# A streaming-encoder layer with experts: when the rows of U are asked for after the first block's choice of experts

## The chip, the cores and the metric

The kernel runs on one core of a Trainium2 chip. Time is device microseconds (us) of one execution, measured on the chip; the profile is one further execution of the same program, taken by the hardware profiler. The engines are TensorE (PE; PEld is its weight load), VectorE (DVE), ScalarE (ACT), GpSimd (POOL) and SyncE (SP). Each engine works through its own list of instructions in order and waits on semaphores for the others; 16 DMA engines move data beside them.

## The reference, cut to what matters

One layer over 1024 tokens of width 1024, all float32: a projection, a gated DeltaNet branch and an attention branch with forgetting, their mix, a LayerNorm, and then PEER, a mixture of 16384 single-neuron experts. Only the last part is touched:

```python
q = (hf @ wq).reshape(t, 8, 2, 128)
scores = einsum('thpd,hpnd->thpn', q, keys)
top_s, top_i = top_k(scores, 16)                       # for each of 8 heads, two lists of 16
cand = top_s[:, :, 0, :, None] + top_s[:, :, 1, None, :]
best_s, best_pos = top_k(cand, 16)                     # 16 experts for each token and head
gate = softmax(best_s)
u = take(u_tab, expert)                                # 128 rows of U for each token
act = gelu(einsum('td,tkd->tk', h, u)) * gate
y = einsum('tk,tkd->td', act, take(v_tab, expert))     # 128 rows of V for each token
h = LayerNorm(alpha * h + y)
```

So each token needs 128 rows of U and 128 rows of V, 4 KB each: 1.07 GB in all.

## The kernel before, in words

Tokens are worked on in 4 blocks (b = 0 to 3) of 256 tokens, each of two tiles of 128. A block goes through the stages PROJECT, DELTA (DeltaNet), ATTEND, MERGE (mix, output projection `wo`, LayerNorm `ln`) and CHOOSE (the 8 heads' choice of experts). Each stage is a list of units, such as `("lev", 1, 3)`; `order()` writes all 456 units of the four blocks into one list, `UNITS`. The units of a block's CHOOSE (for each head: top, top, cand, sel) are interleaved one by one with those of the next block's PROJECT. All engines walk the same list, and after each unit, at step s, each calls its own `experts(s)`, in which the expert work that falls on that step is done.

The expert work flows behind the blocks. Its two streams are:

- U: one row for each of 128 tokens is gathered by one indirect DMA (128 x 4 KB = 524 KB) into one place of a ring of 15 places (`gather_u`, L549, on GpSimd). VectorE then multiplies it with the tokens' hidden rows and sums (a "dot", L844), which frees the place. There are 128 dots for each tile, 1024 in all; dot k belongs to tile k // 128.
- V: 128 rows of one token are gathered by one indirect DMA (`gather_v`, L561), and TensorE sums four such gathers at a time (L1145), which frees their places. There are 1024 too. Tile n's V rows can start only once its 128 dots are done, have gone through Gelu (L589, ScalarE), the product with the gates (L834, VectorE) and a transpose with a copy into a wide form (L1135 on TensorE, L592 on ScalarE).

The function `pace()` decides, when the program is built, how many dots (`DOTS[s]`) and how many V rows (`TOKS[s]`) are done by the end of each step. V follows U at a distance of a tile and 8 rows, at most 4 rows a step; U is held to at most 8 a step, and to `ready`, the number whose experts are chosen by then. Each unit has a rough cost (`SHARE`), and U's share of the rows up to a step follows the summed cost. VectorE does the dots of step s after its own part of unit s; TensorE does the V sums likewise. GpSimd has no units: it walks the same rows in the same order, U and V of a step in turns, and is held back only by the choice (a wait on `s_sel` at each 16th row of U) and by the place in the ring (the row 15 places earlier has to be used up: `place_free`). So up to 15 rows are asked for ahead of their use.

Before the change the first block's CHOOSE (steps 85 to 140) already carries dots: 120 of the first tile's 128. From `("idx", 0, 0)`, step 141, on (`n > first` in `pace()`) the rest follow evenly, up to dot 832 at the end of the unit list; what is left (192 dots and 328 V rows) follows after it, four a step.

Of the kernel before, what the change touches and what calls it, by code (L numbers as in the profile page):

```python
# [12 lines left out]
P = 128  # L13
KB = D // P
T = 256
NB = SEQ // T
# [6 lines left out]
TOPK = 16  # L23
# [43 lines left out]
def share(kind, b):  # L67
    return SHARE[kind] * (1.0 + 0.7 * b if kind == "att" else 1.0)


def pace():

    first = UNITS.index(("idx", 0, 0))
    last = UNITS.index(("idx", NB - 1, 0))
    total = sum(share(kind, b) for kind, b, i in UNITS[first + 1:last + 1])
    dots, toks = [0], [0]
    ready, run, lately = 0, 0.0, 0
    for n, (kind, b, i) in enumerate(UNITS):
        if kind == "sel":
            ready, lately = T * b + (TOPK * (i + 1) if i + 1 < PH else T), 0  # L80
        lately += 1
        if n <= first:
            want = max(0, ready - TOPK) + round(TOPK * lately / 7) if ready else 0
            want = min(want, P - 8)
        else:
            run += share(kind, b)
            want = P - 8 + round((T * (NB - 1) + 64 - P + 8) * run / total)
        dots.append(max(dots[-1], min(want, ready, dots[-1] + 8)))
    while dots[-1] < P * NT:
        dots.append(min(P * NT, dots[-1] + 4))  # L90
    dots += [P * NT] * 48
    for s in range(1, len(dots)):
        edge = P * (toks[-1] // P + 1)
        ready = dots[s] - P - LAG if dots[s] < P * NT else toks[-1] + 4
        if toks[-1] % P == 0 and dots[s - 1] < edge:
            ready = toks[-1]
        toks.append(max(toks[-1], min(ready // 4 * 4, edge, toks[-1] + 4)))
    assert toks[-1] == P * NT and toks[-5] == P * NT
    dotted = [next(s for s in range(len(dots)) if dots[s] >= P * (n + 1)) for n in range(NT)]
    begun = [next(s for s in range(len(toks)) if toks[s] > P * n) for n in range(NT)]  # L100
    summed = [next(s for s in range(len(toks)) if toks[s] >= P * (n + 1)) for n in range(NT)]
    fetch = []
    for n in range(NT):
        stored = UNITS.index(("sel", n // TT, 0)) + 1
        late = next(s for s in range(len(dots)) if dots[s] >= P * (n - 1) + 64) if n else 0
        fetch.append(max(stored, late))
    for n in range(NT):
        assert begun[n] > dotted[n] and (n == 0 or begun[n] > summed[n - 1])
        assert n < 3 or fetch[n] >= summed[n - 3] + 2
        assert fetch[n] <= next(s for s in range(len(dots)) if dots[s] > P * n)  # L110

    place, upos, vpos = 0, [], []
    for s in range(1, len(dots)):
        du, dv = dots[s] - dots[s - 1], toks[s] - toks[s - 1]
        assert du + dv <= NR
        for i in range(max(du, dv)):
            if i < du:
                upos.append(place)
                place += 1
            if i < dv:  # L120
                vpos.append(place)
                place += 1
    return dots, toks, dotted, begun, summed, fetch, upos, vpos


DOTS, TOKS, DOTTED, BEGUN, SUMMED, FETCH, UPOS, VPOS = pace()

U_AT, V_AT = {p: k for k, p in enumerate(UPOS)}, {p: k for k, p in enumerate(VPOS)}
# [1333 lines left out]
```

How the kernel before makes its waits and increments, by code:

```python
            def sm_(b, i):  # L370
                sp.wait_ge(s_proj, projected(b, "sm", 0))
                next_items(b, 0, 1)
# [1 line left out]
            def conv(b, c):  # L374
                if c < 12:
                    sp.wait_ge(s_proj, projected(b, "conv", c))
                    next_items(b, 1 + c, 1)
                if c == 3:
                    sp.wait_ge(s_rows, b + 1)
                    sp.dma_start(d_rows[:, b * T:(b + 1) * T], rows).then_inc(s_rowst, 16)
# [1 line left out]
            def z(b, i):  # L383
                sp.wait_ge(s_proj, projected(b, "z", i))
                next_items(b, 13 + 2 * i, 2)
# [1 line left out]
            def fqk(b, c):  # L387
                sp.wait_ge(s_proj, projected(b, "fqk", c))
                next_items(b, 17 + c, 1)
# [7 lines left out]
            def rT(b, i):  # L397
                sp.wait_ge(s_rowst, 16 * (b + 1))
                for j in range(2):
                    sp.wait_ge(s_mix[j], 4 * b)
                gates(TT * b)
# [1 line left out]
            def prod(b, c):  # L403
                if c == 0:
                    sp.wait_ge(s_scr, PH * b)
                    fetch("mix", 0)
                    sp.wait_ge(s_proj, PB * (b + 1))
                    fetch("mix", 1)
# [1 line left out]
            def wu(b, c):  # L410
                if c + 1 < TT:
                    sp.wait_ge(g["wu"], TT * b + c + 1)
                    gates(TT * b + c + 1)
# [11 lines left out]
            def att(b, m):  # L425
# [1 line left out]
                if m == 0:  # L427
                    sp.wait_ge(g["oT"], TT * (b + 1))
                    for j in range(2):
# [695 lines left out]
        @block.tensor  # L1126
        def _(pe):
            pe.wait_ge(s_const, 1)
```

## Time and profile before

| | us |
|---|---|
| median of 3 runs | 4340.09 (4327.88 to 4340.33) |
| the profiled execution's own time | 4341.68 |
| its span | 4339.9 |
| busy in the span: PE, DVE, POOL, PEld, ACT | 2571.1, 2407.7, 2278.3, 1544.3, 467.2 |
| HBM read over the span | 1286.17 MB, 299 GB/s with the writes |

No engine is busy for more than 59% of the span, so the shares of the whole say little: the stages are limited in different ways, and each has to be read by itself, from the windows of the trace.

### The profile page before, as it was taken

The numbers are of one execution on the slowest core, as the hardware profiler recorded it, in microseconds if no ns is written. First come the engines' busy times: TensorE is split into PE (matmuls) and PEld (weight loads), VectorE is DVE, ScalarE is ACT, GpSimd is POOL, SyncE is SP. The second block draws the span as 40 slices with busy tenths as digits, with TensorE's granted clock in tenths as the row PEclk, the third lists the DMA queues.
The fourth block names the chain that finished last, engine by engine and source line by source line (L and its number), as shares of the span: only waits on it lengthen the run. The fifth ranks groups of instructions, "written<-read, shape, count | busy, mean of one in ns | idle before, by whom it ended". The sixth has DMA issues, their size and how long they took to land.

```text
span 4339.9 us, 36161 instructions
## 1 busy us (share of the span) xinstructions
PE 2571.1 (59%) x11704; PEld 1544.3 (36%) x11704; DVE 2407.7 (55%) x5821; ACT 467.2 (11%) x922; POOL 2278.3 (52%) x2086
## 2 busy tenths in 40 slices
PE   8659755346687457666786676656694533332354
PEld 6447443233364234343463443433362210000011
DVE  3231488766545678665536887655435884444400
ACT  1121111012100010121101111111100000000000
POOL 1000123346653447666754566666663557777765
PEclk9768877667698678887797888777796766555567
DMA  4103456668997789999998899899995879999998
GB/s 155 55 28 135 178 180 243 253 207 317 345 386 303 271 296 379 364 326 364 346 412 320 332 364 391 296 337 350 342 406 213 310 273 366 373 361 370 355 377 319
DMA packets 372060, 1301.62 MB, mean 300 GB/s; under 512 B 39840, under 2 KB 70560, under 8 KB 366752
## 3 DMA queue, kind: packets, MB, share of 16 engines
q0 software_dynamic: 294912, 1073.87, 66.0%
q1 hardware_dynamic: 71200, 212.85, 13.4%
q10 hardware_dynamic: 5760, 12.59, 0.8%
q8 instruction: 95, 1.56, 0.1%
q14 instruction: 93, 0.76, 0.1%
HBM read 1286.17 MB, written 12.98 MB: 299 GB/s over the span
## 4 chain that ended last, share of the span: by engine, by line
PE 25%; DVE 24%; issue 16%; POOL 15%; DMA 8%; DVEq 6%; ACT 3%; another core or an unknown queue 2%; SPq 0%; POOLq 0%; ACTq 0%
DVE ring L844 9%; PE bank L1156 9%; POOL ring L561 9%; POOL ring L549 6%; DMA ring<-in_ev,idxT 5%; PE bank L1145 5%; PE bank L1166 4%; PE bank L1351 2%; PE bank L1318 2%; DMA ring<-in_eu,eidx 2%; DVE arena L797 1%; PE bank L1303 1%; DVEq L794 1%; DVE arena L905 1%
## 5 line engine op out<-in xcount | busy, mean ns | idle before, releaser
L549 POOL DMA_INDIRECT ring<-in_eu,eidx x1024 | 1137.8, 1111 | 1544.3 <-DVE gate L1114 874.0
L844 DVE CUSTOM_DVE_ANT_0 ring<-ring,h_cur 128x1024 f32<-128x1024 f32 x1024 | 1215.3, 1221 | 415.0 <-DMA ring<-in_eu,eidx 404.4
L561 POOL DMA_INDIRECT ring<-in_ev,idxT x1024 | 1128.8, 1102 | 494.8 <-issue 302.6
L1145 PE MATMUL bank<-ring,wide 128*32 128x512 f32 x4096 | 760.6, 874 | 912.4 <-DMA ring<-in_ev,idxT 832.9
L1156 PE MATMUL bank<-arena,wslot 128*128 128x256 f32 (+1 forms) x3904 | 915.5, 394 | 108.5 <-ACT arena L614 29.0
L1156 PEld LDWEIGHTS bank<-arena,wslot 128*128 128x128 f32 (+1 forms) x3904 | 763.1, 198 | 301.4 <-issue 158.4
L1145 PEld LDWEIGHTS bank<-ring,wide 128*32 128x32 f32 x4096 | 149.0, 140 | 1354.8 <-issue 1309.8
L1166 PE MATMUL bank<-arena 128*128 128x128 f32 x1408 | 250.3, 344 | 86.2 <-DVE arena L968 39.4
L1166 PEld LDWEIGHTS bank<-arena 128*128 128x128 f32 x1408 | 227.5, 251 | 120.0 <-issue 67.6
L1318 PE MATMUL bank<-arena 128*128 128x64 f32 x576 | 128.8, 401 | 185.9 <-ACT arena L712 175.7
L1318 PEld LDWEIGHTS bank<-arena 128*128 128x128 f32 x576 | 116.9, 303 | 205.2 <-ACT arena L712 193.9
L1044 DVE TENSOR_TENSOR arena<-arena,bank 128x256 f32<-128x256 f32 x64 | 24.1, 418 | 290.4 <-PE bank L1156 199.1
L1161 PE MATMUL bank<-ident,arena 128*128 128x128 f32 x224 | 53.0, 404 | 186.3 <-DVE arena L816 51.5
L1033 DVE RECIPROCAL arena<-arena 128x1 f32<-128x1 f32 x64 | 10.5, 163 | 226.1 <-PE bank L1318 136.3
L1303 PE MATMUL bank<-arena 64*128 64x512 f32 (+2 forms) x192 | 107.8, 681 | 20.9 <-DMA arena<-d_fv 20.9
L827 DVE SCALAR_TENSOR_TENSOR h_cur<-h_cur,bank 128x512 f32<-128x512 f32 x16 | 10.2, 681 | 194.6 <-PE bank L1145 177.9
L1196 PE MATMUL bank<-wslot,arena 128*128 128x512 f32 x256 | 115.9, 608 | 2.4 <-DMA wslot<-in_w_fv 2.4
L1161 PEld LDWEIGHTS bank<-ident,arena 128*128 128x128 f32 x224 | 39.5, 207 | 214.3 <-DVE arena L816 58.5
L1351 PE MATMUL bank<-wslot,arena 128*128 128x512 f32 x256 | 112.8, 598 | 2.9 <-issue 2.9
L704 ACT ACTIVATE arena<-arena 128x128 f32<-128x128 f32 (+3 forms) x64 | 49.6, 774 | 515.2 <-DVE arena L1028 456.6
L967 DVE TENSOR_TENSOR arena<-arena,bank 128x512 f32<-128x512 f32 x40 | 27.5, 687 | 131.6 <-PE bank L1166 89.1
L791 DVE MAX8 arena<-arena 128x8 f32<-128x128 f32 (+1 forms) x192 | 63.3, 330 | 61.8 <-ACT arena L746 42.1
(195 smaller groups left out, 2107.8 us busy)
## 6 DMA issues: line engine op xcount, KB each, us to landing
wslot<-in_w_mix SPq DMA_DIRECT2D x32, 1536.0 KB
wslot<-in_w_pq SPq DMA_DIRECT2D x64, 576.0 KB
wslot<-in_w_qkv SPq DMA_DIRECT2D x48, 512.0 KB
wslot<-in_w_fqk SPq DMA_DIRECT2D x32, 512.0 KB
wslot<-in_w_out SPq DMA_DIRECT2D x8, 2048.0 KB
ring<-in_eu,eidx POOLq DMA_INDIRECT x1024
ring<-in_ev,idxT POOLq DMA_INDIRECT x1024
arena<-in_xT SPq DMA_DIRECT2D x8, 1024.0 KB
```

The lines of the kernel that those rows point to most:

```text
L549: pool.indirect_dma_start(out=ring[:, UPOS[k] % NR, :], out_offset=None, in_=eu, in_offset=bass.IndirectOffsetOnAxis(ap=eidx[:, n % (2 * T ...
L561: pool.indirect_dma_start(out=ring[:, VPOS[k] % NR, :], out_offset=None, in_=ev, in_offset=bass.IndirectOffsetOnAxis(ap=idxT[:, n % (2 * T ...
L791: dve.max(v16[:, 0:8], vals)
L844: dve.tensor_tensor_reduce(out=row, in0=row, in1=h_cur[:, n % 3, :], scale=1.0, scalar=0.0, op0=ALU.mult, op1=ALU.add, accum_out=dots[:, n ...
L1145: last = pe.matmul(BY[k][32 * j:32 * j + 32, :], wide32[:, at:at + 32], ring[:, VPOS[4 * q + j] % NR, k * 512:(k + 1) * 512], start=(m == ...
L1156: last = pe.matmul(bank, w[:, k0 + k, :], rhs[:, k, :], start=(k == 0), stop=(k == nk - 1))
L1161: last = pe.transpose(bank[:, h * P:(h + 1) * P], src[:, h, :], ident[:, :])
L1166: last = pe.matmul(bank[:, h * P:(h + 1) * P], lhs[:, h, :], rhs[:, h, :], start=True, stop=True)
L1196: last = pe.matmul(B[4 + tt][:, :], xTs[:, k, tt * P:(tt + 1) * P], w[:, kk, :], start=(k == 0), stop=(k == KB - 1))
L1303: last = pe.matmul(B[2 * r + k0 // 512][:, 0:k1 - k0], fqS[rows_, i, qt * P:(qt + 1) * P], kh[rows_, i % 2, k0:k1], start=True, stop=True)
L1318: last = pe.matmul(B[4][:, 0:FD], pT[:, k, :], vh[:, i % 2, k, FD * j:FD * (j + 1)], start=(k == 0), stop=(k == nk - 1))
L1351: last = pe.matmul(B[4 + tt][:, :], mixT[:, k, tt * P:(tt + 1) * P], w[:, k, :], start=(k == 0), stop=(k == KB - 1))
```

## The change

In `pace()`, dots wanted up to the end of the first block's choice are 0 instead of up to 120. After it the wanted number rises at twice `RATE` (0.3628 dots for each unit of summed cost) until it meets the straight line at the simple rate, which ends at 832 dots as before. The limits of 8 a step, of `ready`, and the rule by which V follows U are as they were.

```diff
@@ -73,6 +73,7 @@
     first = UNITS.index(("idx", 0, 0))
     last = UNITS.index(("idx", NB - 1, 0))
     total = sum(share(kind, b) for kind, b, i in UNITS[first + 1:last + 1])
+    RATE = (T * (NB - 1) + 64 - P) / total
     dots, toks = [0], [0]
     ready, run, lately = 0, 0.0, 0
     for n, (kind, b, i) in enumerate(UNITS):
@@ -80,11 +81,12 @@
             ready, lately = T * b + (TOPK * (i + 1) if i + 1 < PH else T), 0
         lately += 1
         if n <= first:
-            want = max(0, ready - TOPK) + round(TOPK * lately / 7) if ready else 0
-            want = min(want, P - 8)
+            want = 0
         else:
+
             run += share(kind, b)
-            want = P - 8 + round((T * (NB - 1) + 64 - P + 8) * run / total)
+            want = min(2 * run * RATE, RATE * run + (T * (NB - 1) + 64 - RATE * total))
+            want = round(min(want, T * (NB - 1) + 64))
         dots.append(max(dots[-1], min(want, ready, dots[-1] + 8)))
```

Worked out from these formulas, the two plans are as follows. "U" are dots and "V" rows of V that fall on the steps; the times are where these steps lie in the trace of before.

| stage (steps) | us in the trace before | U, V before | U, V after |
|---|---|---|---|
| choose, block 0 (85 to 140) | 518 to 900 | 120, 0 | 0, 0 |
| delta, block 1 (142 to 163) | 900 to 1069 | 49, 32 | 97, 0 |
| attend, units 0 to 7 (164 to 171) | 1069 to 1140 | 20, 20 | 40, 0 |
| attend, units 8 to 16, ot (172 to 181) | 1140 to 1217 | 24, 24 | 47, 40 |
| mix (182 to 189) | 1217 to 1325 | 26, 24 | 52, 32 |
| wo, ln, first top (190 to 196) | 1325 to 1391 | 17, 20 | 20, 28 |
| choose, block 1, up to head 1 (197 to 205) | 1391 to 1491 | 16, 16 | 16, 36 |

From step 205 on (272 dots and 136 V rows done in both) the plans differ by at most 8 dots at any step, and from step 422 on by at most 1.

## Rows read from the trace of the kernel before

**Rows 1.** The page: costliest groups (line, engine, operation, count | busy, mean ns | idle before).

```profile
L549 POOL DMA_INDIRECT ring<-in_eu,eidx x1024 | 1137.8, 1111 | 1544.3 <-DVE gate L1114 874.0
L844 DVE CUSTOM_DVE_ANT_0 ring<-ring,h_cur 128x1024 f32<-128x1024 f32 x1024 | 1215.3, 1221 | 415.0 <-DMA ring<-in_eu,eidx 404.4
```

**Rows 2.** Windows: stretch, us; PE, PEld, DVE, ACT, POOL busy; PEclk, DMA share, GB/s.

```profile
518.00:884.00 366.00, 160.00 (x592) 122.41 (x590) 292.66 (x832) 36.77 (x71) 129.30 (x113) 0.72 0.62 223
900.00:1069.00 169.00, 103.28 (x569) 76.83 (x569) 108.20 (x205) 35.81 (x65) 98.54 (x86) 0.73 0.78 271
1069.00:1140.00 71.00, 48.10 (x172) 21.23 (x168) 37.43 (x81) 9.04 (x23) 44.67 (x42) 0.60 0.98 371
1140.00:1217.00 77.00, 53.20 (x228) 25.40 (x221) 43.22 (x95) 12.18 (x28) 49.99 (x46) 0.66 0.87 313
1217.00:1325.00 108.00, 101.53 (x490) 76.48 (x489) 39.54 (x78) 7.87 (x18) 60.75 (x59) 0.98 1.02 412
1325.00:1391.00 66.00, 51.05 (x209) 26.77 (x209) 35.77 (x72) 5.12 (x10) 26.56 (x23) 0.87 0.82 326
1391.00:1491.00 100.00, 40.25 (x190) 24.90 (x188) 74.84 (x211) 12.80 (x22) 34.77 (x32) 0.70 0.60 223
```

**Rows 3.** Waits of VectorE in 518 to 884 (us in total, times, longest), the longest.

```profile
DVE ring L844 <- DMA ring<-in_eu,eidx: 40.1, 16, 5.3
```

**Rows 4.** Window of the dots alone (L844; DVE busy, half the instructions are read-outs).

```profile
518.00:884.00 366.00, 132.93 (x224) 0.72 0.62 223
```

**Rows 5.** Timeline of VectorE: head 1's first dot, and two back to back.

```profile
587.65 1.23 DVE L844 CUSTOM_DVE_ANT_0 ring<-ring,h_cur 128x1024 f32<-128x1024 f32 x1 [4.55 <-DMA ring<-in_eu,eidx]
...
593.23 1.22 DVE L844 CUSTOM_DVE_ANT_0 ring<-ring,h_cur 128x1024 f32<-128x1024 f32 x1
...
594.38 1.22 DVE L844 CUSTOM_DVE_ANT_0 ring<-ring,h_cur 128x1024 f32<-128x1024 f32 x1
```

**Rows 6.** Timeline: from the last choice to the next block's first unit.

```profile
882.71 0.19 DVE L1114 TENSOR_TENSOR gate<-arena 128x32 f32<-128x32 f32 x1
883.69 0.38 ACT L769 ACTIVATE idxT<-bank 128x256 uint32<-128x256 f32 x1 [8.84 <-PE bank L1397]
899.94 1.23 DVE L925 TENSOR_TENSOR arena<-arena 128x1024 f32<-128x1024 f32 x1
```

**Rows 7.** Timeline of VectorE in block 1's levels (the first, one with two dots, the seventh).

```profile
932.46 0.68 DVE L968 TENSOR_TENSOR arena<-arena,bank 128x512 f32<-128x512 f32 x1
...
940.44 0.68 DVE L968 TENSOR_TENSOR arena<-arena,bank 128x512 f32<-128x512 f32 x1
...
945.78 0.68 DVE L968 TENSOR_TENSOR arena<-arena,bank 128x512 f32<-128x512 f32 x1
...
946.98 1.22 DVE L844 CUSTOM_DVE_ANT_0 ring<-ring,h_cur 128x1024 f32<-128x1024 f32 x1
...
950.51 0.69 DVE L967 TENSOR_TENSOR arena<-arena,bank 128x512 f32<-128x512 f32 x1 [1.16 <-PE bank L1166]
951.11 0.68 DVE L968 TENSOR_TENSOR arena<-arena,bank 128x512 f32<-128x512 f32 x1
...
1016.46 0.68 DVE L968 TENSOR_TENSOR arena<-arena,bank 128x512 f32<-128x512 f32 x1
...
1022.07 0.68 DVE L968 TENSOR_TENSOR arena<-arena,bank 128x512 f32<-128x512 f32 x1
```

**Rows 8.** Windows, as rows 2: mix of block 0 (no rows), attend of block 2.

```profile
366.00:439.00 73.00, 72.19 (x334) 62.81 (x332) 8.54 (x23) 6.69 (x15) 0.00 (x0) 1.00 0.44 159
1975.00:2152.00 177.00, 123.34 (x530) 65.21 (x528) 101.63 (x203) 26.95 (x64) 124.24 (x106) 0.67 0.95 355
```

**Rows 9.** Timeline of GpSimd: a gather without dots beside it, and one with.

```profile
904.77 0.94 POOL L549 DMA_INDIRECT ring<-in_eu,eidx  x1 [0.30 <-issue]
...
916.41 1.99 POOL L549 DMA_INDIRECT ring<-in_eu,eidx  x1 [0.31 <-issue]
```

**Rows 10.** Waits of VectorE in 900 to 1069 (the longest).

```profile
DVE arena L967 <- PE bank L1166: 21.1, 8, 5.7
```

## The prediction

> **What bounds the kernel now.** I read the page first: gathers of U, gathers of V and dots have 1024 instructions each, and the dots and the U gathers alone keep VectorE and GpSimd busy for 1215 and 1138 us [rows 1]. No engine is full over the span, so I went to the windows of the stages that the change touches [rows 2]. The reader is to see three kinds of stage in them.
>
> In the first block's choice (518 to 884) VectorE is busy 293 of 366 us, TensorE 160, and the DMA engines are at a share of 0.62. The list of VectorE's waits there [rows 3] has one long entry: 40.1 us, 16 times, for rows of U; all others are short. So VectorE's own list of work is the clock of this stage, and the wait is part of it: at each head GpSimd may ask for new rows only after the choice (L1114), so the first dot comes 4.55 us later [rows 5].
>
> In block 1's delta stage (900 to 1069) no engine is full. VectorE, ScalarE and TensorE hand one chain to and fro. VectorE waits for TensorE (21.1 us before L967) [rows 10] and the dots lie in these gaps [rows 7].
>
> From 1069 to 1325 the DMA engines are at 0.98, 0.87 and 1.02, with 371, 313 and 412 GB/s. In the mix stage TensorE is nearly full as well: block 0, without any row, took 73 us for seven of these eight units (10.4 us each) [rows 8]; block 1 takes 108 us for eight (13.5). There a further row costs what 524 KB take at 412 GB/s, 1.27 us.
>
> **What goes.** 112 dots lie in 518 to 884, counted by half of the 224 instructions, 132.9 us busy with read-outs [rows 4]. Back to back they come every 1.145 us (593.23 to 594.38, [rows 5]), so 112 take 128.2 us. The waits for rows go with them: 40.1. After the last choice there are 8 more dots: L1114 ends at 882.9 and the next block starts at 899.94 [rows 6], of which 17.0 go except for the 1.2 that the start needs for the transposed indices (L769 ends at 884.07). That is 128.2 + 40.1 + 15.8 = 184.1. Some of ScalarE's and TensorE's turnarounds, until now hidden behind dots, will show: I allow 1 us a head, 8 in all, which leaves **177 saved**. From below: were TensorE the next limit, its 160 us of work at a granted clock of 0.72 would need 160 of the 198 us that VectorE's list still takes, so it fits; should half of its remaining slack be unusable, about 19 more are lost. If it ran this stage at 0.50 of full speed instead of 0.72, 160 would become 230, and 32 of the saving would go. Bounds: 140 to 184.
>
> GpSimd doesn't follow the steps. It still asks for rows 0 to 14 at once when the first head is chosen, and then stands at the full ring. These 15 cost nothing beside a DMA share of 0.62, and the new stage starts with a full ring instead of a wait for rows.
>
> **What comes back, stage by stage** (the counts of rows are those of the two plans).
>
> Delta, block 1: 48 more dots, 32 fewer V rows. A level's own work is 1.8 us on VectorE (L967 starts 0.60 before L968, and the first dot 1.20 after it), and the whole round is 5.3 us (from one L968 to the next, 945.78 to 951.11) [rows 7]. With two dots 2.3 us of the round are filled, so four make 1.8 + 4.6 = 6.4, 1.1 more; three fit. Seven of the ten later levels have four: 7, of which I take 4, since TensorE loses the V sums that sit between its levels. The two first levels get 8 dots, 1.8 + 9.2 = 11.0 us against 8.0 (932.46 to 940.44) and 5.6 (1016.46 to 1022.07) [rows 7]: 8. The two prod units get 1 and 2 more, 3.4. The units wu, ws, o and og get 14 more, 16 us, and half of it falls in waits for TensorE and the state: 8. Sum 23, taken as **25**. Bounds: 0 if all falls in waits as those of [rows 10], 55 if none does (48 x 1.145).
>
> Attend, units 0 to 7: 40 rows before and after, only all of U. VectorE's 37.4 busy us [rows 2] grow by 20 dots, 22.9, to 60 of 71 us, still under the stage's length, and TensorE is rid of five V sums: **0**, bounds -3 and 8.
>
> Attend, units 8 to 16: 87 rows instead of 48. Before, 77 us x 313 GB/s = 24.1 MB; 39 rows add 20.4, so 44.5 MB. At the 412 GB/s of mix this takes 108 us, at the 371 of the units before it 120, at the 355 of block 2's attend [rows 8] 125. This is attend, so I take 371: **+43**, bounds 31 and 60. GpSimd gives a similar number: a gather takes 0.94 us and 0.30 between two, but up to 1.99 while dots run [rows 9]. With 9 rows a unit and 5.7 us of dots at about the middle (1.85 us a row) it is 3.1 rows in the dots and 5.9 x 1.24 = 7.3 us after them, 13.0 a unit against the DMA's 13.
>
> Mix: 84 rows instead of 50, 34 x 1.27 = **+43**, bounds 36 and 67 (62.3 MB at 355 GB/s are 175 us).
>
> wo, ln, first top: 11 more rows, 14 us at 412 GB/s, in a stretch at 0.82: **+10**, bounds 2 and 15.
>
> Choice of block 1 up to head 1: the 20 V rows that were behind come here, 25 us of transfer, into a stretch of 100 us at share 0.60. Most is hidden, but rows of V stand behind those U rows that wait for a choice: **+5**, bounds -5 and 15. After it the plans are alike.
>
> Sum: 25 + 0 + 43 + 43 + 10 + 5 = **126 back against 177 saved: 51 us less**. Against the profiled execution's 4341.7 this is 4291; the median shown is 1.6 lower, which I leave aside. Rows are only moved; the saving is what 120 dots cost on VectorE with their waits, the price is what they cost on DMA engines that are nearly full.
>
> The Trainium skill, on the page "DMA: Bandwidth & Descriptors", section "Where 436 GB/s comes from", says that for transfers between HBM and SBUF the memory side binds at about 358 GB/s. The trace disagrees in mix, where 412 GB/s were moved; by that rule mix and the late attend units would come out as in rival 1. The page "GPSIMD Engine Reference", quick table, says that GpSimd shares its SBUF interface with VectorE instructions that have two SBUF inputs; the doubled gather beside the dots agrees with it, and it would speak against packing dots closely.
>
> **Rivals.**
> 1. The DMA engines do not give more than some 355 GB/s to this mixture of rows, as in block 2's attend (0.95 share at 355 GB/s, [rows 8]). Then late attend is 125 to 137 us (+54), mix 175 (+67), the rest +15, with delta 25: 161 back, 16 saved, 4326. Against it: mix's 412.
> 2. The delta and attend stages hide more than I give them. Block 1's delta has 57 us of VectorE waits in seven entries, of which [rows 10] is the largest, DMA at 0.78 has room, and TensorE without V sums gets shorter. Delta +8, late attend +31, mix +36, the rest +8, early attend -3: 80 back against 180, 100 saved, 4242 to 4262.
> 3. The saved stage finds a second clock: TensorE at the low level, or ScalarE's turnarounds. Then 140 instead of 177: 14 saved, 4328. For it: a granted clock of 0.72 there. Against: the denser the matmuls, the higher the clock in these rows (0.98 with TensorE at 94% in mix).
> 4. Slower: the ring chokes. With 9 to 11 rows a step and 15 places, GpSimd can run only 1.4 to 1.7 steps ahead, instead of 2.3 in mix now. If a step's last rows aren't requested until the step before has used its own, TensorE waits for V ahead of the next unit's matmuls (it works in order, and VectorE and ScalarE wait behind it), so that transfers and matmuls stand one behind the other. Mix would be 10.4 + 1.8 for the V sum + 6 rows x 1.27 + some 5 us from request to landing (the 4.55 of [rows 5]) = 25 us a unit, +92; attend 8.5 + 4 x 1.27 + 5 = 18.6, +90; with 40 for the rest 222 back, 45 slower, 4387. It decides once the wait before L1145 for V rows is over 8 us a unit; now GpSimd is ahead of both.
>
> A fifth, that the change does not move the rows at all, fails: GpSimd cannot ask for row 15 before the dot of row 0.
>
> **How the numbers follow.** Forecast 0.50 (own range 4265 to 4322), rival 1 0.14, rival 2 0.16, rival 3 0.08, rival 4 0.12. The range of 8 in 10 runs from 4252 to 4345: beneath it half of rival 2's lower side, above it rival 4. About 0.3%, 13 us, is what a measurement of this kernel can tell from no change (4327 to 4353). Faster takes the forecast, rival 2 and half of rivals 1 and 3: 0.75. The same takes the other halves: 0.12. Slower: rival 4 and a little beside, 0.13.
>
> **What would show it.** In the profile after: the first head's choice still at 518, but the last at 705 to 715 instead of 883, with no dots between. Block 1's delta at 190 to 200 us instead of 169. Late attend at 115 to 125, mix at 145 to 160 with a DMA share near 1. From the second choice on every stage as long as before and all of it about 50 us earlier. I am wrong if the choice's DVE idle time for others than rows grows past 20 us, if delta swallows its dots (under +10) or pays them all (over +50), or if mix takes over 180.

## The result, and the profile after

| | us | ratio to before |
|---|---|---|
| before, median of 8 runs | 4338.21 (4327.88 to 4350.68) | 1 |
| changed, median of 8 runs | 4410.50 (4402.38 to 4420.61) | 1.0167 (1.0150 to 1.0184) |
| the changed kernel's profiled execution | 4392.6, span 4390.8 | |

The change makes the kernel 72 us slower, where 51 us faster was forecast. The two profiled executions lie 51 us apart, so the stages below add up to 51 and not to 72.

The page after, the same two groups as [rows 1] (line numbers are two higher in VectorE's and GpSimd's parts):

```profile
L551 POOL DMA_INDIRECT ring<-in_eu,eidx x1024 | 1153.2, 1126 | 1597.4 <-DVE gate L1116 741.9
L846 DVE CUSTOM_DVE_ANT_0 ring<-ring,h_cur 128x1024 f32<-128x1024 f32 x1024 | 1213.0, 1221 | 453.5 <-DMA ring<-in_eu,eidx 434.6
L1147 PE MATMUL bank<-ring,wide 128*32 128x512 f32 x4096 | 779.6, 896 | 1046.1 <-DMA ring<-in_ev,idxT 976.0
```

The work is the same. The third line has the news: TensorE stood 976 us for rows of V, 832.9 before. The windows of the changed kernel, the columns as in [rows 2]; the seven stretches are the stages of [rows 2] in the same order, the eighth is the whole choice of block 1, the ninth that of block 2:

```profile
517.00:711.00 194.00, 148.49 (x586) 115.02 (x585) 162.45 (x607) 36.90 (x70) 14.32 (x15) 0.90 0.45 153
713.00:915.00 202.00, 101.17 (x440) 87.56 (x440) 161.93 (x299) 34.74 (x63) 131.33 (x93) 0.64 0.72 241
915.00:1001.00 86.00, 35.28 (x94) 20.27 (x94) 60.39 (x124) 11.91 (x26) 52.59 (x42) 0.50 0.86 300
1001.00:1129.00 128.00, 65.58 (x263) 27.52 (x267) 71.67 (x144) 12.88 (x29) 99.13 (x84) 0.58 0.95 351
1129.00:1262.00 133.00, 106.81 (x512) 77.75 (x504) 64.39 (x119) 7.46 (x17) 91.34 (x78) 0.90 1.02 406
1262.00:1363.00 101.00, 67.83 (x269) 28.62 (x270) 44.96 (x87) 6.65 (x11) 62.36 (x56) 0.80 0.97 384
1363.00:1479.00 116.00, 56.04 (x269) 30.94 (x267) 75.47 (x213) 13.95 (x22) 48.19 (x44) 0.74 0.66 247
1380.00:1812.00 432.00, 241.66 (x1093) 137.72 (x1093) 288.25 (x820) 42.85 (x76) 243.29 (x222) 0.76 0.84 319
2388.00:2755.00 367.00, 222.33 (x1013) 133.21 (x1013) 275.27 (x800) 39.91 (x73) 210.39 (x193) 0.80 0.87 331
```

And the kernel before in the two last stages, which had no row ahead of the prediction:

```profile
1408.00:1785.00 377.00, 225.56 (x1013) 134.92 (x1013) 278.77 (x807) 39.76 (x74) 216.49 (x195) 0.79 0.86 326
2364.00:2690.00 326.00, 216.44 (x981) 130.30 (x981) 272.71 (x798) 42.90 (x76) 207.48 (x186) 0.81 0.95 364
```

The reader is to see two things. The first window is the forecast gain: 366 us have become 194. The last two are the loss that the forecast did not have: the choices of blocks 1 and 2 take 432 and 367 us instead of 377 and 326, at a lower DMA share than a full stage has (0.84 and 0.87), with no engine full. Where head 2 of block 1's choice ends, TensorE stands 26.94 us for rows of V behind a gate at which GpSimd stands 33.14 us; these lines are shown further down.

How far the changed kernel is behind (+) or ahead (-) at marks that both have (the last gate L1114/L1116 of a head, the first instruction of a delta stage, or, for the attend and mix stages, the end of the last dot planned for them):

| mark | before, us | changed, us | changed - before |
|---|---|---|---|
| block 1 delta begins | 899.9 | 713.2 | -187 |
| its dots end (step 163) | 1068.7 | 916.2 | -153 |
| attend 7 (step 171) | 1140.4 | 1002.4 | -138 |
| ot (step 181) | 1217.3 | 1126.4 | -91 |
| mix (step 189) | 1323.3 | 1273.8 | -50 |
| choice of block 1, head 0 | 1408.1 | 1380.4 | -28 |
| head 1 | 1491.4 | 1479.0 | -12 |
| head 7 | 1783.1 | 1809.0 | +26 |
| choice of block 2, head 0 | 2364.2 | 2388.1 | +24 |
| head 7 | 2689.4 | 2754.1 | +65 |
| choice of block 3, head 7 | 3582.3 | 3637.2 | +55 |

Up to step 205, head 1's region, the change is ahead, by 12 us. It then loses 38 us in the rest of block 1's choice and 41 in block 2's, though the two plans differ there by at most 8 dots of some hundreds.

### The profile page after: what moved, and what is told of

It reads as the page before. It is cut to its first block, busy times and chain, and to the rows that moved or that the text cites. A ratio compares the mean times of both kernels' runs of the same rounds, so it can differ in the third digit from the quotient of the medians.

```text
span 4390.8 us, 36162 instructions
## 1 busy us (share of the span) xinstructions
PE 2596.5 (59%) x11704; PEld 1557.0 (35%) x11704; DVE 2410.6 (55%) x5821; ACT 469.1 (11%) x923; POOL 2301.0 (52%) x2086
## 4 chain that ended last, share of the span: by engine, by line
PE 26%; DVE 20%; POOL 20%; issue 16%; DMA 8%; DVEq 5%; ACT 3%; another core or an unknown queue 2%; SPq 0%; POOLq 0%; ACTq 0%
POOL ring L563 11%; PE bank L1158 10%; POOL ring L551 9%; DVE ring L846 8%; DMA ring<-in_ev,idxT 6%; PE bank L1147 5%; PE bank L1168 4%; PE bank L1320 2%; PE bank L1353 1%; PE bank L1198 1%; DVE arena L907 1%; DMA ring<-in_eu,eidx 1%; DVE arena L1030 1%; DVE arena L799 1%
## 5 line engine op out<-in xcount | busy, mean ns | idle before, releaser
L551 POOL DMA_INDIRECT ring<-in_eu,eidx x1024 | 1153.2, 1126 | 1597.4 <-DVE gate L1116 741.9
L1147 PE MATMUL bank<-ring,wide 128*32 128x512 f32 x4096 | 779.6, 896 | 1046.1 <-DMA ring<-in_ev,idxT 976.0
L1158 PE MATMUL bank<-arena,wslot 128*128 128x256 f32 (+1 forms) x3904 | 904.8, 391 | 46.5 <-ACT arena L616 21.0
L1158 PEld LDWEIGHTS bank<-arena,wslot 128*128 128x128 f32 (+1 forms) x3904 | 756.9, 196 | 240.4 <-issue 107.2
L1168 PE MATMUL bank<-arena 128*128 128x128 f32 x1408 | 267.1, 361 | 102.8 <-DVE arena L970 54.8
L1168 PEld LDWEIGHTS bank<-arena 128*128 128x128 f32 x1408 | 244.3, 267 | 135.0 <-issue 74.8
L1320 PEld LDWEIGHTS bank<-arena 128*128 128x128 f32 x576 | 114.7, 298 | 229.0 <-ACT arena L714 222.3
```

The lines of the kernel that those rows point to most:

```text
L551: pool.indirect_dma_start(out=ring[:, UPOS[k] % NR, :], out_offset=None, in_=eu, in_offset=bass.IndirectOffsetOnAxis(ap=eidx[:, n % (2 * T ...
L1147: last = pe.matmul(BY[k][32 * j:32 * j + 32, :], wide32[:, at:at + 32], ring[:, VPOS[4 * q + j] % NR, k * 512:(k + 1) * 512], start=(m == ...
L1158: last = pe.matmul(bank, w[:, k0 + k, :], rhs[:, k, :], start=(k == 0), stop=(k == nk - 1))
L1168: last = pe.matmul(bank[:, h * P:(h + 1) * P], lhs[:, h, :], rhs[:, h, :], start=True, stop=True)
L1320: last = pe.matmul(B[4][:, 0:FD], pT[:, k, :], vh[:, i % 2, k, FD * j:FD * (j + 1)], start=(k == 0), stop=(k == nk - 1))
```

## The experiments

Theory T1: the new line puts U some 6 dots nearer to the newest choice. GpSimd works in order; a U row whose expert isn't chosen yet (a gated row) stops it, and with it all that stands behind. Rivals: T2, what step 205 inherits (V late, the ring full of U); T3, transfers moved out of the first choice come back wherever they go. All ratios are to the kernel before on the same chip. Its median was 4361 to 4364 us in these runs, so ratios are compared, not times.

### Head or line (e1_line_late, e2_line_only)

e1 is the changed kernel with one more branch, so that from step 205 on the old line holds:

```diff
             want = round(min(want, T * (NB - 1) + 64))
+            if n >= 205:
+                want = P - 8 + round((T * (NB - 1) + 64 - P + 8) * run / total)
```

> The changed plan up to step 205, and from there the line of the kernel before (U some 6 dots further back). Theory T1: the changed kernel stood 12 to 28 us ahead at the second block's first choices and lost 54 us in that choice and 41 us in the third block's because its new line puts U closer to the newest choice; then this kernel keeps its lead: the second choice costs at most 10 us more than before, and the whole is 10 to 30 us faster than before (4308 to 4330). Rival T2: the loss comes from what step 205 inherits (V late, ring full of U), not from the line: then the second choice still loses 30 to 50 us and the whole is at 4370 to 4410. Rival T3: moved transfers are given back wherever they go, for the DMA engines are nearly full: between, 4350 to 4380.

Measured: 0.9963 (0.9948 to 0.9977), 16 us faster than before. In its trace block 1's choice is 18 us longer than before, not 10 at most, but 16 of these lie ahead of head 1's mark, where the plan is still the changed one; block 2's is 5 us longer. e2 is the other half: the kernel before, and from step 205 on the new line.

```diff
             want = P - 8 + round((T * (NB - 1) + 64 - P + 8) * run / total)
+            if n >= 205:
+                rate = (T * (NB - 1) + 64 - P) / total
+                want = round(min(2 * run * rate, rate * run + (T * (NB - 1) + 64 - rate * total), T * (NB - 1) + 64))
```

> The plan of before up to step 205 (120 dots in the first choice), and from there the changed line (U 4 to 7 dots further ahead). T1 (the line costs): 60 to 90 us slower than before, with the second and third block's choices longer by some 40 us each, 4400 to 4430. T2 (what step 205 inherits costs): within 15 us of before. T3: within 15 us, since six rows earlier are only 8 us of transfer.

Measured: 1.0165 (1.0141 to 1.0188), 72 us slower. In its trace the first 205 steps are as before within 1 us, then block 1's choice is 44 us longer and block 2's 53. So the whole loss belongs to the line. T2 falls, and T3 falls as the cause of the loss, since the rows that e2 moves are 8 at most. For the first part of the plan T3 is nearly right: of the 187 us that the first choice saved, 174 had come back by step 205. What the change was made for, no rows during the first choice, is worth 16 us.

### The distance to the choice (e4_margin, e7_low_line, e8_low_lag, e10_lower, e9_none_low)

e4 is the changed kernel with U held back in the choices:

```diff
+        if n >= 205 and kind in ("sel", "top", "cand", "sm", "conv", "z", "rT", "fqk", "fv"):
+            want = min(want, ready - 12)
         dots.append(max(dots[-1], min(want, ready, dots[-1] + 8)))
```

> The changed kernel, with U held 12 dots behind what is chosen in the choices of blocks 1 and 2 from step 205 on. T1 in its sharper form (VectorE and TensorE wait for rows that GpSimd may not ask for before the choice, and V rows queue behind them): the losses of 54 and 41 us in these two choices shrink to under 15 each, the whole is 50 to 90 us below the changed kernel (4320 to 4360). If instead it is the amount of rows in these stages, holding U back changes little: within 20 us of the changed kernel.

Measured: 1.0120 (1.0098 to 1.0142), 20 us below the changed kernel. That is at the edge of what was expected if holding U back changes little, and far from the 50 to 90 us of T1's sharper form, so this run speaks against that form. Its plan has a second difference: U stands still at `ready - 12` and jumps by 8 and 8 after each choice. In its trace head 2 of block 1's choice is reached 58 us after head 1 (78 in the changed kernel), and heads 4 and 5 then take 55 and 64 us (46 and 50). That the hold helps and the jumps take it back is a reading of these lengths, not shown: e11 below takes a jump away and gains nothing that is clear of noise.

e7 is the kernel before with its line simply 8 dots lower:

```diff
+            if n >= 205:
+                want = want - 8 if n < 391 else max(dots[-1], want)
```

> The kernel before with its line 8 dots lower from step 205 to 391 (it is back on the old line by step 422). T1: the distance of U to the newest choice is what counts, and a larger one helps: 15 to 50 us faster than before, from the second and third choice. If the cost comes from rows displaced into the full stages or any departure from the line: 10 us slower to 10 us faster.

Measured: 0.9897 (0.9861 to 0.9933), 45 us faster. Six dots nearer cost 72 us and eight further away win 45; that is T1's sign on both sides. Block 1's choice lasts 328 us from head 0 to head 7 instead of 375, block 2's 314 instead of 325.

e3 and e8 belong to the first choice. e3 is the kernel before, with a head's dots starting two steps later, behind the 4.5 us that their rows need to land:

```diff
-            want = max(0, ready - TOPK) + round(TOPK * lately / 7) if ready else 0
+            want = max(0, ready - TOPK) + round(TOPK * max(0, lately - 2) / 7) if ready else 0
```

> The kernel before, with one edit: in the first block's choice a head's dots start two steps later, so that VectorE does not wait for rows that could only be asked for after the choice. If the 40 us of waits for rows in that stage are on VectorE's path and nothing takes their place, 25 to 40 us faster than before (4298 to 4313), all of it between 518 and 884 us, and no step later changes. Rival: the waits only move to the later dots of the head (GpSimd asks for a row each 1.25 us, VectorE uses one each 1.145 us): under 10 us.

Measured: 0.9920 (0.9899 to 0.9941), 36 us faster. Its waits of VectorE for rows in that stage are 6.5 us, where [rows 3] has 40.1:

```profile
DVE ring L844 <- DMA ring<-in_eu,eidx: 6.5, 5, 2.0
```

So this stage's waits can be had without moving a single row to a later stage. e8 has both edits:

> e7_low_line together with e3_lag (a head's dots start two steps later in the first choice). If both work at different places they add: 45 to 85 us faster than before if T1 holds, about 35 if only the lag in the first choice counts.

Measured: 0.9847 (0.9799 to 0.9895), 66 us faster: they act at different places and nearly add (45 + 36). e10 puts the line 16 lower instead of 8:

```diff
-                want = want - 8 if n < 391 else max(dots[-1], want)
+                want = want - 16 if n < 391 else max(dots[-1], want)
```

> e8_low_lag with the line 16 dots lower instead of 8. A distance of a whole head (16 rows) between U and the choice leaves no gated row among the 15 that GpSimd asks for ahead: if that is what counts, another 10 to 40 us below e8 (ratio 0.975 to 0.983). If 8 was enough, or the rows put off come back as transfers in block 3's full stages: the same as e8 to 20 us slower than it.

Measured: 0.9851 (0.9820 to 0.9882), the same as e8; 8 was enough. e9 is the changed plan up to step 205 with the line 8 lower after it:

```diff
             want = round(min(want, T * (NB - 1) + 64))
+            if n >= 205:
+                want = P - 8 + round((T * (NB - 1) + 64 - P + 8) * run / total)
+                want = want - 8 if n < 391 else max(dots[-1], want)
```

> The changed plan up to step 205 (no dots in the first choice, double pace after it), and from there before's line less 8 dots, as in e7_low_line. e1_line_late was 16 us faster than before and e7_low_line 45; if head and line act at different places they add: 50 to 70 us faster than before (ratio 0.984 to 0.989), that is still not clearly past e8_low_lag's 0.9847. If the first part's gain needs the later slack in the DMA engines: 35 to 50 us.

Measured: 0.9867 (0.9827 to 0.9907), 58 us faster: the first part's 16 and the line's 45 add. It isn't distinguishable from e8, which does the first choice's dots where they were.

### Without gates (e5b_free_before, e6b_free_line, e12_free_spread)

These three ask for U's rows with fixed indices. GpSimd then has no gate, whatever the plan; the output is not the layer's.

```diff
-                if c % TOPK == 0:
-                    pool.wait_ge(s_sel, PH * (n // TT) + c // TOPK + 1)
+                if k == 0:
+                    pool.wait_ge(s_fix, 1)
+                    pool.wait_ge(s_sel, 1)
...
-                        ap=eidx[:, n % (2 * TT), c // TOPK, c % TOPK:c % TOPK + 1], axis=0),
+                        ap=fixu[:, c % TOPK:c % TOPK + 1], axis=0),
```

> The kernel before, but the rows of U are asked for with fixed indices (127p + 16(c mod 16) for partition p and column c) instead of the chosen experts', so GpSimd never waits for a choice behind the very first; the output is not the layer's. It is the reference for the next run and prices the gates. T1 (GpSimd, in order, stands at the gate of each head with V rows queued behind): the first choice loses its 40 us of waits for rows, the second and third choices get shorter by 20 to 60 us each; 60 to 150 us faster than before. If the gates cost nothing beyond the first choice: 30 to 45 us faster.

Measured: 0.9665 (0.9634 to 0.9697), 142 us faster than the kernel before: that is what all its gates cost. The first choice is 38 us shorter, block 1's 57 and block 3's 26, but block 2's only 9, where 20 to 60 were expected. There is no sign that fixed rows are cheaper to fetch than chosen ones: from the end of step 163 to that of step 189, the attend and mix stages with their full DMA engines, this kernel takes 254.3 us and the kernel before 254.6.

> The same fixed indices with the plan of e2_line_only (before's up to step 205, the changed line after). T1 says that the line costs its 72 us only through the gates: within 15 us of e5b_free_before. If the cost of the line is in the number of rows in the choices, in the ring or in transfers, it is there without gates too: 50 to 80 us slower than e5b_free_before.

Measured: 0.9747 (0.9716 to 0.9779), 32 us slower than e5b. Neither expectation: without gates the line costs 32 instead of 72, so some 40 of the 72 need the gates. In the traces its share lies in heads 1 to 3 of block 1's choice, 128 us against 93 for e5b. There the plan jumps, because `want` is far over `ready` and the new head lets it go: 8 and 4 dots in the two steps after the choice, with 4 V rows each. So a second cause was to be tested, the jump. e11 spreads these dots over the head, with gates, and e12 is the same without:

```diff
+        if 205 <= n < 256:
+            want = min(want, ready - TOPK + round(TOPK * lately / 7))
         dots.append(max(dots[-1], min(want, ready, dots[-1] + 8)))
```

> The same plan with fixed indices, so without gates. With the jump (e6b) this lost 38 us on e5b between the first and third head of block 1's choice. If the jump is the whole of that part, this kernel is within 10 us of e5b (ratio 0.9665) and the choice of block 1 as short; if the amount of rows is, it stays at e6b's 0.9747. The output is not the layer's.

Measured: 0.9671 (0.9650 to 0.9691), within 3 us of e5b: without gates the jump is the whole cost (its profiled execution keeps 16 of the 40 us in block 1's choice, the runs do not).

> e2_line_only (72 us slower than before, 32 of it without gates) with its dots spread evenly over a head in block 1's choice instead of the jump behind the choice (8 and 4 in the first two steps); the number at the head's end is the same. If the jump is what costs (VectorE and TensorE stand until 8 + 4 rows asked for one after the other have landed), the 30 us that e2 loses in heads 1 to 3 of that choice shrink to about 10 and the whole is 15 to 30 us below e2 (ratio to before 1.009 to 1.013). If being ahead is what costs, however it is reached: within 8 us of e2 (1.015 to 1.018).

Measured: 1.0153 (1.0127 to 1.0178), against e2's 1.0165: with gates, taking the jump away gives nothing that can be told from noise. Without the jump in block 1's choice, then, the line costs 67 us with gates and 3 without (e11, and e12 against e5b), and this loss is all the gates'. With the jump it costs 72 with gates and 32 without: the jump alone makes less than half of it.

### Which wait it is (e13_v_first_before, e14_v_first_line, e15_v_first_low)

A gate can hurt in two ways: VectorE waits for the gated row itself, or TensorE waits for V rows that need no choice but stand behind it in GpSimd's list. The edit changes GpSimd's order and the places in the ring alone: U rows that need a new choice come behind the V rows of two steps, that of the choice itself and the next. V rows of later steps still stand behind them. Dots and sums stay on their steps. `AHEAD` is 2, and `gated` holds the step of each head's `sel`.

```diff
+            g = gated[PH * (k // T) + k % SEL // TOPK] if k % T < SEL else 0
+            keys.append((max(s, g + AHEAD), i, 0, k))
+        keys += [(s, i, 1, toks[s - 1] + i) for i in range(toks[s] - toks[s - 1])]
...
+    for place, (_, _, kind, k) in enumerate(sorted(keys)):
+        (upos, vpos)[kind].append(place)
...
+            for p in range(2 * P * NT):
+                if p in U_AT:
+                    gather_u(U_AT[p])
+                else:
+                    gather_v(V_AT[p])
```

> The kernel before with only GpSimd's order and the ring's places changed: in it a U row that needs a new choice comes behind the V rows of the two steps after that choice (68 of 2048 gathers change place in the changed plan, about as many here); dots and V sums stay on their steps. If V rows standing behind a gated U row are what costs (TensorE waits 13 times for them in block 1's choice, up to 28.7 us): 15 to 60 us faster than before. If VectorE's own wait for the gated U rows is what costs: 5 us faster to 15 us slower (they are asked for later).

Measured: 0.9926 (0.9907 to 0.9945), 32 us faster than before. V rows that stand behind gated U rows do cost, in the kernel before too.

> The same reordering on e2_line_only (ratio to before 1.0165). If queued V rows are the way in which the line costs with gates: most of the 72 us goes, 1.000 to 1.007. If the gated U rows' own lateness is: 1.014 to 1.022.

Measured: 1.0052 (1.0031 to 1.0073), against 1.0165 for e2: 49 us less. That meets the first expectation, but the expectation left out that the same order gains 32 us without the line. Against e13 (0.9926) the line still costs 55 us with V first, where it costs 72 without. The 17 us between are no more than what the intervals of the four ratios leave open.

Nor is the queue empty in e14. At the gate of head 3, and then TensorE:

```profile
1613.56 0.94 POOL L553 DMA_INDIRECT ring<-in_eu,eidx  x1 [19.91 <-DVE gate L1116]
...
1625.58 1.88 POOL L565 DMA_INDIRECT ring<-in_ev,idxT  x1 [0.30 <-issue]
...
1636.46 3.64 PE L1147 MATMUL bank<-ring,wide 128*32 128x512 f32 x16 [34.05 <-DMA ring<-in_ev,idxT]
```

From the first line on GpSimd asks for eight U rows that this choice opens; the four V rows of a later step come only after them, and TensorE stood 34.05 us for these.

> The same reordering on e8_low_lag, the fastest correct kernel so far (0.9847). There few gated rows are asked for ahead, so little is left: 0.976 to 0.985 by the first view, 0.984 to 0.990 by the second.

Measured: 0.9805 (0.9785 to 0.9826), 85 us faster than the kernel before: a lower line, a later start in the first choice, and V ahead of gated U. It is the lowest ratio of all kernels that compute the layer, but its interval overlaps that of e8 (0.9847, 0.9799 to 0.9895), so what the order of GpSimd adds here, 18 us, isn't clear of noise.

Two waits move with the times, TensorE's for V rows and VectorE's for U rows. For block 1's choice (head 0 to head 7, all in us; "idle" is the length without TensorE's busy time):

| kernel | length | TensorE for V rows | TensorE idle | VectorE for U rows | GpSimd at gates | ratio of the whole |
|---|---|---|---|---|---|---|
| changed | 429 | 182.6 | 188 | 60.8 | 128.2 | 1.0167 |
| e2 (line) | 419 | 180.5 | 187 | 59.0 | 146.3 | 1.0165 |
| e14 (line, V first) | 386 | 99.4 | 176 | 45.0 | 94.5 | 1.0052 |
| before | 375 | 133.5 | 150 | 34.1 | 106.3 | 1 |
| e13 (V first) | 341 | 80.5 | 138 | 23.8 | 70.2 | 0.9926 |
| e7 (low line) | 328 | 104.2 | 112 | 19.5 | 79.4 | 0.9897 |
| e15 (all three) | 322 | 48.6 | 119 | 11.3 | 69.1 | 0.9805 |

The column of TensorE's V waits must not be compared between the two orders. In the three kernels with V first, TensorE also stands 37 to 38 us under another name, before the transpose of the next tile's weights, in head 1's stretch, in which the kernel before stands 37.2 us for V rows. In e13:

```profile
1441.66 0.45 PE L1134 MATMUL bank<-ident,wgt 128*128 128x128 f32 x1 [37.45 <-DVE h_cur L826]
```

From before to e13 TensorE's idle time falls by 12 us, not by the 53 of the V column. VectorE's waits for U rows follow the lengths without exception, though they change by less than the lengths do.

## Why the prediction was wrong, point by point

**What goes: right.** 177 were forecast (the sum less the allowance is 176) and 187 came, 3 more than the upper bound of 184. VectorE's list was the clock of the first choice. Its waits in the changed kernel, all of them together some 5 us, show that nothing took the place of the rows:

```profile
DVE arena L907 <- issue: 1.9, 2, 1.5
DVE arena L904 <- issue: 1.5, 1, 1.5
DVE arena L860 <- ACT arena L606: 0.8, 1, 0.8
```

Rival 3 was wrong in the other direction: the denser stage was granted 0.90 instead of 0.72.

**What comes back up to step 205: right in kind, 48 too small.** Forecast and measured, stage by stage (from the marks above):

| term | forecast | measured |
|---|---|---|
| delta | 25 | 34 |
| attend 0 to 7 | 0 | 15 |
| attend 8 to 16, ot | 43 | 47 |
| mix | 43 | 41 |
| wo, ln, first top, to head 0 | 10 | 22 |
| choice of block 1 to head 1 | 5 | 15 |
| sum | 126 | 174 |
| net with the saving | -51 | -12 |

The two terms sized by the DMA engines' 371 and 412 GB/s were right within 4 us. In late attend that is partly luck: the stage moved 351 GB/s, which is rival 1's rate. Mix moved 406 GB/s at share 1.02, so the Trainium skill's 358 for transfers from HBM ("DMA: Bandwidth & Descriptors", section "Where 436 GB/s comes from") doesn't bind here, as forecast. The terms that failed were those where I let the rows hide. In the early attend units I counted VectorE's busy time (60 of 71 us) and took the rest as room. It was busy 60.4 us as counted, but the stage took 86: the waits of the changed kernel there are one chain through three engines (the first of them was 50.5 us before),

```profile
ACT arena L706 <- DVE arena L1030: 67.5, 8, 9.8
PE bank L1320 <- ACT arena L714: 45.2, 7, 6.7
DVE arena L1035 <- PE bank L1320: 21.3, 7, 3.3
```

and dots put on VectorE can delay its next reduction (L1030), for which ScalarE waits. The granted clock was 0.50 there (0.60 before, [rows 2]). How the 15 us divide between the delay by dots and the slower clock was not tested. Delta did hide part of its dots: 48 more cost 34 us, where they would take 55 back to back. In wo and ln, and in the choice's first heads, V's catching up was on the path: TensorE stood for V rows (20.3 us in 1262 to 1363, none in the kernel before) before the next unit's matmuls. Of the 20 V rows in the choice I had said "Most is hidden".

**"After it the plans are alike": wrong, and this alone turned the sign.** This is the step that failed: the line behind step 205 was put at nothing, and by e2 it costs 72 us. The sum ended at step 205 because the plans differ by 8 dots at most from there. I compared the number of rows. What counts is which rows they are, relative to the choice (e2 and e7), and that their expert isn't known yet (e11 and e12): at step 215, the end of head 2's choice, the old plan asks for one row that this choice opens (dot 288), the new one for seven, and four V rows stand between and behind them. The two traces show the place. GpSimd in the changed kernel (start, us, engine, line):

```profile
1557.75 0.94 POOL L551 DMA_INDIRECT ring<-in_eu,eidx  x1 [33.14 <-DVE gate L1116]
1558.99 0.94 POOL L563 DMA_INDIRECT ring<-in_ev,idxT  x1 [0.30 <-issue]
1560.23 0.94 POOL L551 DMA_INDIRECT ring<-in_eu,eidx  x1 [0.30 <-issue]
1561.48 0.94 POOL L563 DMA_INDIRECT ring<-in_ev,idxT  x1 [0.30 <-issue]
```

and TensorE in the same kernel:

```profile
1545.64 1.05 PE L1378 MATMUL bank<-wslot,arena 128*128 128x128 f32 x8
1573.63 3.64 PE L1147 MATMUL bank<-ring,wide 128*32 128x512 f32 x16 [26.94 <-DMA ring<-in_ev,idxT]
1577.21 4.10 PE L1158 MATMUL bank<-arena,wslot 128*128 128x256 f32 x16
```

GpSimd stood 33.14 us at the gate; the first V row behind it was asked for at 1558.99, though its expert had been known since block 0's choice; the fourth was asked for about 8 us later. TensorE, whose next task is the sum of these four, stood 26.94 us, and the projection matmuls of block 2 (L1158), which VectorE's next units need, stood behind it. Before, such a place exists too (25.30 us at 1570.16), and TensorE's total there is 133.5 us in 13 waits; the new line makes it 182.6 in 17. The totals over block 1's choice, before,

```profile
PE bank L1145 <- DMA ring<-in_ev,idxT: 133.5, 13, 28.7
```

```profile
POOL ring L549 <- DVE gate L1114: 106.3, 4, 42.6
```

and changed:

```profile
PE bank L1147 <- DMA ring<-in_ev,idxT: 182.6, 17, 26.9
```

```profile
POOL ring L551 <- DVE gate L1116: 128.2, 5, 33.8
```

and e15, in its shorter choice (with 37.3 us more before the transpose, as above):

```profile
PE bank L1146 <- DMA ring<-in_ev,idxT: 48.6, 12, 12.3
```

What is shown: the line costs 72 us (e2), some 40 of them through the gates (e6b), and all that is left once the jump is taken out (67 with gates in e11, 3 without in e12). What is not shown is how the loss divides between TensorE's waits for V rows behind the gate and VectorE's own for the gated U rows. V first takes 49 us from the line's kernel but 32 from the kernel before, and leaves the line a cost of 55. VectorE's waits for U rows in block 1's choice grow as well, before and changed:

```profile
DVE ring L844 <- DMA ring<-in_eu,eidx: 34.1, 15, 4.7
```

```profile
DVE ring L846 <- DMA ring<-in_eu,eidx: 60.8, 28, 4.7
```

In block 2's choice they grow from 7.2 to 26.0 us.

**The rivals.** Rival 4 named the right victim, TensorE in order behind V rows, with VectorE and ScalarE behind it, but put it in attend and mix, as a ring too short for 9 to 11 rows a step. Its own test was a wait of over 8 us a unit before the V sums. In mix TensorE waited 34.1 us in five waits over eight units, and the stage cost what transfers cost. The ring was long enough; the gate was what held GpSimd up. I had named V rows behind gated U rows, but with 5 us up to head 1 of block 1's choice and with nothing behind it. Rival 2 didn't come about. Rival 1's 161 us back lie nearest to the 174 that were measured up to step 205, but by luck: it had mix at +67, where 41 came, and the early attend units, wo and the choice came dearer instead.

The range (4252 to 4345) failed because all its cases shared the step that was wrong. e1, the change without its line, lies inside it (0.9963 of 4338 is 4322), but with 16 us instead of the 51 forecast: the terms that were too small had taken the rest.

## What to carry to other kernels

Where one engine issues two streams in order and one of them waits for a result that isn't there yet, compare plans by the distance between that stream and its condition, not by row counts: a row of the free stream behind a gated one can be late by the gate's wait. Order such a list by when a row can be asked for, not only by when it is used. Before work is moved away from a stage because it waits there, see whether starting it a few microseconds later (e3) takes the wait away with nothing moved; and when rows are moved into a chain of several engines, do not take one engine's idle time as room: the early attend units cost 15 us where VectorE seemed to have the room.

## What the runs showed of the hardware that was not expected

With the dots gone from the first choice TensorE did the same work in 194 us at a granted clock of 0.90, where it had 0.72 over 366 us: the mean lies nearer to the 2.4 GHz level when the matmuls stand closer together. In the early attend units it was the other way, 0.60 before and 0.50 (the 1.2 GHz level) in the changed kernel with 35.28 us of matmuls in 86. The forecast had the direction of the first, in what it held against rival 3, and had priced only a fall to 0.50 in the first choice; neither of the two was in its sum.
